# Down products of the feed-forwards in the seven-product block scheme, and 1/rms of the up branch moved behind them

## Chip, cores and metric

The kernel runs on one core of one Trainium2 chip. The metric is the device time of one execution in microseconds; a comparison takes the median of several runs. Shorter is better.

## What is computed

One sequence of 512 tokens with 1024 features passes a first block (pooling, latent attention, memory attention, a mixture of experts), then a second block of two layers over 528 tokens (16 meta tokens are put in front). The change is in the second block's feed-forwards, two to a layer, four in all:

```python
def rms_norm_2(x, g):
    xf = x.astype(jnp.float32)
    y = xf * lax.rsqrt(jnp.mean(xf * xf, axis=-1, keepdims=True) + EPS)
    return (y * g.astype(jnp.float32)).astype(x.dtype)

def swiglu(h, w_in, w_out):
    gate, up = jnp.split(h @ w_in, 2, axis=-1)
    return (jax.nn.silu(gate) * up) @ w_out
...
    for l in range(DEPTH_2):
        h = h + 0.5 * swiglu(rms_norm_2(h, ffn1_norm[l]), ffn1_w_in[l], ffn1_w_out[l])
        h = h + hybrid_mixer(rms_norm_2(h, mix_norm[l]), w_in[l], sink_a[l], rpb_b[l], qnorm_c[l], knorm_c[l],
                             w_branch[l], w_out[l], pos, row, col)
        h = h + 0.5 * swiglu(rms_norm_2(h, ffn2_norm[l]), ffn2_w_in[l], ffn2_w_out[l])
    return rms_norm_2(h, final_norm)[:, META:]
```

The hidden width is 2816, that is 22 units of 128 columns. All is fp32 accuracy: every operand is split into a high part in fp32r and a low part (the rest), and a product is three matmuls, high x high, high x low, low x high.

## The kernel before

Features lie on the partitions and tokens along the free axis: X holds 8 chunks of 128 features by 528 tokens (512 in the last feed-forward). A feed-forward goes through its 22 units in groups of 8, 8 and 6. For a group, `unit_pair` first makes the gate and up columns, alternating: a *pair* is two units of gate (even number) or the same two of up (odd), over all 1024 features. A pair is a 2 x 2 block product, (two column blocks) x (two feature halves) x (two token halves), done with seven block products in place of eight. They are named after the combination of weight blocks that each reads and run in the order A11, S1, S2, A12, S3, S4, A22. Each has four slices of 128 features and twelve matmuls of 264 columns (256 in the last feed-forward): for each slice high x high and high x low, then the four with the low weights. The activation combinations are seven *variants*, made once for each feed-forward (`fast_hi`, `fast_lo`).

What lies between the products holds their order together. A11 fills the bank EDGE; ScalarE copies it to the bank W (L1769, "W copy"); S1 fills V, and ScalarE keeps it in SBUF as `fifth_product` (L1784, "fifth"). S2 adds to EDGE; VectorE then makes EDGE + fifth in bank Q (L2798, `q_begun`, called q), and only then may S3 add to EDGE. After S3 VectorE makes EDGE + fifth again (L2809, `v_added`, called v), and only then may A22 run. A12, S3 with v, S4 and A22 finish the corners C11, C22, C12 and C21 of the result. `scale_corner` (L2766) multiplies a corner, by 1/rms (gate) or by the kept silu (up); ScalarE takes silu of the gate corner (L1754), or copies the up corner as the high part of the hidden unit (L1756); `take_corner` multiplies silu by 1/rms once more (L2775), for the up branch, or makes the low part (L2773). So 1/rms of both branches lies on the hidden units.

Beside this, each pair prepares the weights of the next: SyncE loads 1 MB (`load_pair`, two buffers by parity, sent when the last low part of the pair before has been made), GpSimd makes the sum S1 (L3120) and four low parts (L3132), VectorE the differences S2 (L2711), S3 (L2708) and S4 (L2714), each 128 x 512, and three low parts (L2719), ScalarE the seven high parts (L1701). Every engine runs its instructions in the written order; `settle` is a drain of VectorE.

Then the group's down products: for each of the 8 output chunks a plain product over its units (L1327 and L1332), into two accumulators in turn; the weights come as panels, split by ScalarE (L1423) and GpSimd (L3104) two panels ahead, and `add_to_x` (L2302) adds half of the result to X. In the last group the next stage's work on the finished chunk follows at once: `mixer_chunk` (gain, high and low part L2757, square, sum of squares L2746) in front of the mixer, `operand_chunk` (the seven variants L2729, L2732, L2734 with high and low parts, L1706 and L2724, and squares) in front of the next layer, squares alone at the end. In the first feed-forward X still lacks the first block's final norm, which `invert_final` (L3062) and `scale_final` (L3067) put on behind the first group's pairs.

## Time and profile before

| | |
|---|---|
| median of 3 runs | 3572.75 us (3572.55 to 3584.01) |
| span of the profiled execution, first to last instruction | 3578.6 us; no other time of it is recorded, it lies 5.9 above the median |
| TensorE busy | 3406.9 us, 95% |
| VectorE, ScalarE, GpSimd busy | 1850.0, 1445.3, 1515.0 us |
| mean granted clock of TensorE | 0.983 of full speed |

A busy share of an engine is a mean over stages that differ; the feed-forwards' matmul lines (L1276, L1327, L1332) hold 37% of the chain of work that ended last. In the rows below PE is TensorE's matmul, DVE is VectorE, ACT is ScalarE, POOL is GpSimd. The duration of a row contains the tail that overlaps with the next instruction of its engine, so back-to-back instructions start closer together than their durations say.

### The profile page before, as it was taken

What the parts mean: (1) busy time and instruction counts of PE and PEld (TensorE: products, weight loads), DVE (VectorE), ACT (ScalarE), POOL (GpSimd) and SP (SyncE); (2) the same over time, 40 slices, a digit from 0 to 9 for tenths busy, and PEclk for the clock granted to TensorE, in tenths of its full rate; (3) what the DMA queues carried; (4) which work ended last, traced back from release to release, by engine and by line L of the source; (5) the groups of instructions that cost most, each with busy time, mean ns of one, the idle gap of its engine ahead of it and who ended that gap; (6) DMA issues with size and microseconds to landing.
All of it is one profiled execution on the core that took longest, in us unless ns stands there. A gap on an engine that the chain in (4) does not pass through costs nothing.

```text
span 3578.6 us, 62840 instructions
## 1 busy us (share of the span) xinstructions
PE 3406.9 (95%) x23756; PEld 2924.5 (82%) x23756; DVE 1850.0 (52%) x3698; ACT 1445.3 (40%) x2684; POOL 1515.0 (42%) x1180
## 2 busy tenths in 40 slices
PE   8999998999599999999999999999999999999998
PEld 6776876333299998989899999999997888779997
DVE  4645446111475466142648564756464335567546
ACT  4334222011353346243635453645345335445433
POOL 3331442233165552323135565556542334156554
PEclk9999998999899999999999999999999999999999
DMA  3211224998332221222113232223221222032321
GB/s 123 79 58 36 94 93 177 363 356 346 123 107 95 85 76 60 88 82 83 42 60 118 89 113 89 90 95 107 91 79 45 97 79 89 25 114 99 107 101 65
DMA packets 102210, 386.19 MB, mean 108 GB/s; under 512 B 22800, under 2 KB 23632, under 8 KB 83920
## 3 DMA queue, kind: packets, MB, share of 16 engines
q1 hardware_dynamic: 84032, 363.63, 28.5%
q10 hardware_dynamic: 4112, 10.78, 0.9%
q0 software_dynamic: 13824, 8.44, 0.8%
q8 instruction: 166, 2.72, 0.3%
q14 instruction: 76, 0.62, 0.1%
HBM read 433.09 MB, written 16.78 MB: 126 GB/s over the span
## 4 chain that ended last, share of the span: by engine, by line
PE 80%; DVE 7%; issue 6%; POOL 2%; ACT 2%; DMA 1%; DVEq 1%; SPq 0%; POOLq 0%; ACTq 0%
PE ps L1276 24%; PE ps L758 14%; PE ps L1327 9%; PE ps L762 7%; PE ps L774 5%; PE ps L1332 4%; PE ps L1123 4%; PE ps L904 3%; PE ps L922 2%; PE ps L1133 2%; POOL w_lo L3104 2%; PE ps L891 2%; DMA e_w_lo<-in_wexp,cs 1%; DVE fast_lo L2724 1%; DVEq L1956 1%
## 5 line engine op out<-in xcount | busy, mean ns | idle before, releaser
L3104 POOL TENSOR_TENSOR w_lo<-raw,w_hi 128x512 fp32r<-128x512 f32 (+2 forms) x640 | 819.1, 1301 | 1410.4 <-ACT w_hi L1423 1410.3
L1423 ACT ACTIVATE w_hi<-raw 128x1024 fp32r<-128x1024 f32 (+2 forms) x320 | 328.9, 1028 | 986.7 <-PE ps L762 473.0
L758 PE MATMUL ps<-hid_hi,w_hi 128*128 128x264 f32 (+2 forms) x1392 | 365.1, 318 | 0.2 <-ACT w_hi L1423 0.2
L758 PE MATMUL ps<-hid_lo,w_hi 128*128 128x264 f32 (+2 forms) x1392 | 362.2, 316 | 0.0
L1276 PE MATMUL ps<-fast_hi,front_hi 128*128 128x264 f32 (+1 forms) x1056 | 274.5, 290 | 34.7 <-DVE fast_lo L2724 25.7
L1327 PE MATMUL ps<-h_hi,w_hi 128*128 128x264 f32 (+1 forms) x1232 | 283.5, 300 | 0.0
L1327 PE MATMUL ps<-h_lo,w_hi 128*128 128x264 f32 (+1 forms) x1232 | 283.2, 299 | 0.0
L1276 PE MATMUL ps<-fast_lo,front_hi 128*128 128x264 f32 (+1 forms) x1056 | 272.9, 289 | 0.0
L758 PEld LDWEIGHTS ps<-hid_hi,w_hi 128*128 128x128 f32 x1392 | 230.7, 188 | 19.8 <-issue 1.0
L758 PEld LDWEIGHTS ps<-hid_lo,w_hi 128*128 128x128 f32 x1392 | 230.9, 188 | 17.2
L2302 DVE SCALAR_TENSOR_TENSOR X<-ps,X 128x528 f32<-128x528 f32 (+1 forms) x96 | 67.5, 703 | 325.8 <-PE ps L1332 325.6
L1276 PEld LDWEIGHTS ps<-fast_hi,front_hi 128*128 128x128 f32 x1056 | 203.9, 193 | 37.8 <-DVE fast_lo L2724 17.0
L762 PE MATMUL ps<-hid_hi,w_lo 128*128 128x264 f32 (+2 forms) x1392 | 232.9, 317 | 0.8 <-POOL w_lo L3104 0.8
L762 PEld LDWEIGHTS ps<-hid_hi,w_lo 128*128 128x128 f32 x1392 | 199.6, 188 | 19.5 <-POOL w_lo L3104 1.2
L3132 POOL TENSOR_TENSOR front_lo<-merged,front_hi 128x512 fp32r<-128x512 f32 x132 | 204.2, 1561 | 12.8 <-ACT front_hi L1701 12.8
L1276 PEld LDWEIGHTS ps<-fast_lo,front_hi 128*128 128x128 f32 x1056 | 203.7, 193 | 0.4 <-issue 0.2
L1327 PEld LDWEIGHTS ps<-h_hi,w_hi 128*128 128x128 f32 x1232 | 197.0, 188 | 7.7 <-DVE h_lo L2773 0.2
L1327 PEld LDWEIGHTS ps<-h_lo,w_hi 128*128 128x128 f32 x1232 | 196.7, 188 | 7.3
L1332 PE MATMUL ps<-h_hi,w_lo 128*128 128x264 f32 (+1 forms) x1232 | 184.0, 299 | 0.0
L1276 PE MATMUL ps<-fast_hi,front_lo 128*128 128x264 f32 (+1 forms) x1056 | 174.2, 288 | 0.0
L1332 PEld LDWEIGHTS ps<-h_hi,w_lo 128*128 128x128 f32 x1232 | 165.4, 188 | 7.5
L1276 PE MATMUL ps<-fast_hi,back_lo 128*128 128x264 f32 (+1 forms) x1056 | 170.1, 283 | 0.0
(469 smaller groups left out, 8398.3 us busy)
## 6 DMA issues: line engine op xcount, KB each, us to landing
raw<-in_w SPq DMA_DIRECT2D x270, 512.0 KB, 3.3
qb<-in_wp SPq DMA_DIRECT2D x44, 1024.0 KB, 4.8
e_hid_hi<-in_wexp SPq DMA_DIRECT2D x24, 1024.0 KB, 7.4
e_hid_lo<-in_wexp SPq DMA_DIRECT2D x24, 1024.0 KB, 10.4
merged<-in_wp SPq DMA_DIRECT2D x44, 512.0 KB, 3.2
cs<-in_wp SPq DMA_DIRECT2D x44, 512.0 KB, 4.1
merged<-in_wexp SPq DMA_DIRECT2D x16, 1024.0 KB, 7.0
e_h_lo<-in_wexp SPq DMA_DIRECT2D x16, 1024.0 KB, 9.6
```

Source lines behind the costliest of these rows:

```text
L758: pe.matmul(ps[:, 2 * b + bank, 0:m], wh, v[:, at:at + m], start=(k == 0 and i == 0), stop=False)
L762: ins = pe.matmul(ps[:, 2 * b + bank, 0:m], wl, ah[:, at:at + m], start=False, stop=k == last)
L774: ins = pe.matmul(ps[:, 2 * b + bank, 0:m], u, v[:, at:at + m], start=(k == 0 and i == 0), stop=(k == last and i == 2))
L891: ins = pe.matmul(scores_of(shape, t, h)[:, col:col + n], s.query(h), rhs, start=True, stop=True)
L904: ins = pe.transpose(turned_of(shape, h)[:, P * m:P * (m + 1)], slot_of(shape, t, h)[:, col:col + P], ident)
L1123: ins = pe.matmul(ps[CAP * e:CAP * (e + 1), to, :], x_at[:, P * k + CAP * e:P * k + CAP * (e + 1)], weights[e][:, cols], start=k == 0, sto ...
L1276: return pe.matmul(out, weights[:, P * k:P * (k + 1)], acts[:, k, cols], start=opening, stop=last, skip_group_check=not one.opens)
L1327: pe.matmul(ps[:, 2 * b + bank, 0:m], w(slot, k)[0], v[:, col:col + m], start=(k == 0 and i == 0), stop=False)
L1332: ins = pe.matmul(ps[:, 2 * b + bank, 0:m], w(slot, k)[1], acts[k][0][:, col:col + m], start=False, stop=k == units - 1)
L1423: act.activation(w_hi[:, slot, 0:width * P], raw[:, slot, 0:width * P], ACT.Copy).then_inc(hi_done, 1)
L3104: ins = pool.tensor_tensor(w_lo[:, slot, cols], raw[:, slot, cols], w_hi[:, slot, cols].bitcast(F32), ALU.subtract)
L3132: pool.tensor_tensor(lo_at(i), src, hi_at(i).bitcast(F32), ALU.subtract).then_inc(pair_lo_pool, 1)
```

## The change

The units go in groups of 6, 8 and 8, and a list (`PLAN`) holds for each group its gate and up pairs, and then four down pairs: two output chunks by two halves of the group's units by two token halves, with the same seven products, three or four slices deep. A feed-forward has 34 pairs in place of 22; the down panels are gone, the pair's 1 MB load is padded with zeros where it is three slices deep.

The hidden units must now exist as seven variants. VectorE writes the up corners times silu into `staged`, then variant 0; GpSimd makes three more (`variants`, in `pair_work`); ScalarE and VectorE make their high and low parts in three instructions each (`hidden_high`, `hidden_low`), placed in the following pair. The first down pair of a group takes the last slice of each product last and waits for it (`late`). Silu goes straight to SBUF, and nothing multiplies it by 1/rms; a corner of a down pair is multiplied by 1/rms (`corner_rooted`), drained, and added to X, half a chunk at a time. The next stage's chunks of the last group are done two at a time in the pair behind (`chunks`). `invert_final` and `scale_final` stand at the start of the first group's down pairs. The loads of `masks` and `near` stand behind the first feed-forward, as `masks` now holds the root of the first block's final norm.

```diff
-GROUPS = (8, 8, 6)
-LAST_UNITS = GROUPS[-1]
-PAIRS = N_FF
+GROUPS = (6, 8, 8)
+GATE, UP, DOWN = "gate", "up", "down"
+PLAN = []
+for _g, _units in enumerate(GROUPS):
+    PLAN += [(_kind, _g, _j) for _j in range(_units // 2) for _kind in (GATE, UP)]
+    PLAN += [(DOWN, _g, _j) for _j in range(DC // 2)]
+PAIRS = len(PLAN)
...
+            def unit_pair(number, n, first, behind):
...
+                late = kind == DOWN and j == 0
+                made = 3 * (units_ready(number) - 1)
...
+                        if late:
+                            pe.wait_ge(hid_ready, made)
...
+                    early = deep - 1 if late else deep
+                    for k in range(early):
+                        part(k, hi, False, one.opens and k == 0)
+                        part(k, hi, True)
...
+                    for k in range(early):
+                        ins = part(k, lo, False, False, k == deep - 1)
+                    if late:
+                        pe.wait_ge(hid_ready, made + {A11: 1, S1: 1, S2: 2, A12: 3, S3: 2, S4: 3, A22: 3}[i])
+                        part(early, hi, False)
+                        part(early, hi, True)
+                        ins = part(early, lo, False, False, True)
                     ins.then_inc(product_done, 1)
...
+            def hidden_high(number, part, m):
+                u, (v, count) = unit_pair_of(number), VARIANTS[part]
+                if part == 0:
+                    act.wait_ge(t_one, u + 1)
+                    if in_tail(number):
+                        act.wait_ge(product_done, 7 * (number + 1))
+                else:
+                    act.wait_ge(t_rest, 2 * u + part)
+                act.activation(hidden(number, PLAN[number % PAIRS][2], v, count, m, False), flat(v_staged(m)[:, v + (v > 0):v + (v > 0) + count, :]),
+                               ACT.Copy).then_inc(hid_hi_done, 1)
...
+            def corner(number, one, m):
+                act.wait_ge(corner_scaled, 4 * unit_pair_of(number) + one + 1)
                 at = corner_at(number, one, m)
-                if number % 2 == 0:
-                    act.activation(at, at, ACT.Silu).then_inc(corner_acted, 1)
-                else:
-                    act.activation(unit_part(h_hi, j, one, m), at, ACT.Copy).then_inc(corner_acted, 1)
-            def ffn(step, n=L, load_layer=None):
+                act.activation(silu_at(one, m), at, ACT.Silu).then_inc(corner_taken, 1)
...
+                for i, (kind, g, j) in enumerate(PLAN):
+                    number = PAIRS * step + i
+                    first, more = i == 0, chained(number)
+                    before = PLAN[i - 1][0] if i else None
+                    closes = g == len(GROUPS) - 1 and kind == DOWN
+                    if before == UP:
+                        hidden_high(number - 1, 0, m)
+                    act.wait_ge(product_done, 7 * number + A11 + 1)
+                    if number:
+                        act.wait_ge(corner_taken, 4 * (number - 1) + C11 + 1)
+                    act.activation(ps[:, W_BANK, 0:m], ps[:, bank_of(number, EDGE), 0:m], ACT.Copy).then_inc(w_begun, 1)
...
+                    if before == UP:
+                        hidden_high(number - 1, 1, m)
+                        hidden_high(number - 1, 2, m)
+                    if before == GATE:
+                        corner(number - 1, C21, m)
+                    if closes and j:
+                        chunks(number - 1)
+                    if i:
+                        pair_high(number, A22)
+                    if more:
+                        pair_high(number + 1, A11)
...
-            act.dma_start(masks[:, :], tables[:, COLUMNS["band"][0]:COLUMNS["band"][0] + COLUMNS["band"][1]])\
-               .then_inc(table_in, 16)
...
+            def hidden_low(number, part, m):
+                (v, count), k = VARIANTS[part], PLAN[number % PAIRS][2]
+                ve.wait_ge(hid_hi_done, 3 * unit_pair_of(number) + part + 1)
+                ve.tensor_tensor(hidden(number, k, v, count, m, True), flat(v_staged(m)[:, v + (v > 0):v + (v > 0) + count, :]),
+                                 hidden(number, k, v, count, m, False).bitcast(F32), ALU.subtract).then_inc(hid_ready, 1)
...
+            def corner_begun(number, one, m):
                 row, half, _, behind = CORNER[one]
+                kind = PLAN[number % PAIRS][0]
                 ve.wait_ge(product_done, 7 * number + behind + 1)
                 at = corner_at(number, one, m)
-                by = silu_at(one, m) if number % 2 else inverse[:, half * m:(half + 1) * m]
-                ve.tensor_tensor(at, at, by, ALU.mult).then_inc(corner_scaled, 1)
-            def take_corner(number, j, one, m):
+                if kind == GATE:
+                    ve.tensor_tensor(at, at, inverse[:, half * m:(half + 1) * m], ALU.mult).then_inc(corner_scaled, 1)
+                elif kind == UP:
+                    if one == C11:
+                        ve.wait_ge(corner_taken, 4 * number)
+                    ve.tensor_tensor(staged_at(one, m), at, silu_at(one, m), ALU.mult).then_inc(corner_taken, 1)
+                    if one == C12:
+                        v = v_staged(m)
+                        settle()
+                        ve.tensor_tensor(v[:, 0, :], v[:, 2, :], v[:, 1, :], ALU.subtract).then_inc(t_one, 1)
+                else:
+                    corner_rooted(number, one, m)
+                    settle()
+                    x = X[:, chunks_of(number)[row], L - 2 * m + half * m:L - 2 * m + (half + 1) * m]
+                    ve.scalar_tensor_tensor(x, at, 0.5, x, ALU.mult, ALU.add).then_inc(corner_taken, 1)
+            def corner_rooted(number, one, m):
                 half = CORNER[one][1]
-                ve.wait_ge(corner_acted, 4 * number + one + 1)
                 at = corner_at(number, one, m)
-                if number % 2:
-                    ins = ve.tensor_tensor(unit_part(h_lo, j, one, m), at, unit_part(h_hi, j, one, m).bitcast(F32), ALU.subtract)
-                else:
-                    ins = ve.tensor_tensor(silu_at(one, m), at, inverse[:, half * m:(half + 1) * m], ALU.mult)
-                ins.then_inc(corner_taken, 1)
-            def ffn(step, n=L):
+                ve.tensor_tensor(at, at, inverse[:, half * m:(half + 1) * m], ALU.mult)
...
+                    if kind == DOWN and step == 0 and g == 0:
+                        if j == 0:
+                            invert_final()
+                        for d in chunks_of(number):
+                            scale_final(d)
+                    if closes and j == 0:
+                        ve.memset(merged[:, 0, :], EPS * D / P)
+                    if before is not None:
+                        corner_begun(number - 1, C21, m)
+                    if before == UP:
+                        hidden_low(number - 1, 0, m)
+                    settle()
+                    if more:
+                        pair_sum(number + 1, S2)
+                    if before == UP:
+                        hidden_low(number - 1, 1, m)
+                        hidden_low(number - 1, 2, m)
+                    if closes and j:
+                        chunks(number - 1)
+                    if first:
+                        ve.wait_ge(root_ready, step + 1)
+                    ve.wait_ge(product_done, 7 * number + S2 + 1)
+                    ve.wait_ge(fifth_kept, number + 1)
+                    settle()
+                    ve.tensor_tensor(ps[:, Q_BANK, 0:m], edge, fifth_product[:, 0:m], ALU.add).then_inc(q_begun, 1)
...
+                        corner_begun(number, C11, m)
+                    ve.wait_ge(product_done, 7 * number + S3 + 1)
+                    ve.tensor_tensor(v_at, edge, fifth_product[:, 0:m], ALU.add).then_inc(v_added, 1)
...
+                    settle()
+                    corner_begun(number, C22, m)
...
+                    corner_begun(number, C12, m)
+                    if more:
+                        pair_low(number + 1, S4)
...
+            def variants(number, m):
+                u, v = unit_pair_of(number), v_staged(m)
+                pool.wait_ge(t_one, u + 1)
+                pool.tensor_tensor(v[:, 3:5, :], v[:, 7:8, :].to_broadcast([P, 2, m]), v[:, 0:3:2, :], ALU.subtract).then_inc(t_rest, 1)
+                pool.wait_ge(corner_taken, 4 * number + C21 + 1)
+                pool.wait_ge(t_rest, 2 * u + 1)
+                pool.tensor_tensor(v[:, 5, :], v[:, 6, :], v[:, 3, :], ALU.subtract).then_inc(t_rest, 1)
...
+                pair_lows(number, (A12,))
+                if number % PAIRS and PLAN[number % PAIRS - 1][0] == UP:
+                    variants(number - 1, m)
+                pair_lows(number, (A22,))
...
+            for j in range(DC // 2):
+                def down(k, d, high):
+                    return block_of(w2, at + half * high + k, P * order[2 * j + d])
+                fast.append(blocks(down, half))
```

## Rows read from the trace of the kernel before

**Rows 1.** Stretches: us, busy us (count) of each engine, clock, DMA share, GB/s
```profile
2019.62:2066.29 46.67, 46.67 (x387) 46.67 (x386) 7.20 (x13) 8.74 (x10) 20.05 (x16) 1.00 0.23 75
2066.29:2148.42 82.13, 82.13 (x674) 82.13 (x674) 61.40 (x124) 46.03 (x102) 54.98 (x41) 1.00 0.32 113
...
2256.69:2291.70 35.01, 35.01 (x288) 34.81 (x287) 26.56 (x39) 21.87 (x33) 18.05 (x16) 1.00 0.24 76
...
3346.07:3425.47 79.40, 79.40 (x673) 79.40 (x673) 62.87 (x123) 45.97 (x102) 53.93 (x40) 1.00 0.33 117
3425.47:3469.73 44.26, 44.26 (x195) 36.06 (x194) 7.49 (x14) 8.58 (x11) 20.70 (x17) 1.00 0.23 75
```

**Rows 2.** Timeline of TensorE: first matmuls of A12 and A22 of one pair
```profile
2091.05 0.29 PE L1276 MATMUL ps<-fast_hi,fourth_hi 128*128 128x264 f32 x1
...
2095.46 0.29 PE L1276 MATMUL ps<-fast_hi,sixth_hi 128*128 128x264 f32 x1
```

**Rows 3.** Timeline of VectorE in the same pair: start, us, instruction
```profile
2091.32 0.44 DVE L2798 TENSOR_TENSOR ps<-ps,s_all 128x264 f32<-128x264 f32 x1 [1.56 <-PE ps L1276]
2091.67 1.02 DVE L2708 TENSOR_TENSOR ps<-merged 128x512 f32<-128x512 f32 x1
...
2093.99 0.43 DVE L2766 TENSOR_TENSOR ps<-ps,kv 128x264 f32<-128x264 f32 x1
2094.33 0.43 DVE L2809 TENSOR_TENSOR ps<-ps,s_all 128x264 f32<-128x264 f32 x1
2094.85 0.44 DVE L2766 TENSOR_TENSOR ps<-ps,kv 128x264 f32<-128x264 f32 x1
...
2097.18 0.43 DVE L2766 TENSOR_TENSOR ps<-ps,kv 128x264 f32<-128x264 f32 x1
```

**Rows 4.** Timeline of ScalarE, a high part of weights in the next pair
```profile
2099.15 0.63 ACT L1701 ACTIVATE sixth_hi<-cs 128x512 fp32r<-128x512 f32 x1
```

**Rows 5.** Timeline of GpSimd, the sum S1 and the wait ahead of it
```profile
2095.77 1.29 POOL L3120 TENSOR_TENSOR merged<-qb 128x512 f32<-128x512 f32 x1 [1.92 <-DMA qb<-in_wp]
```

**Rows 6.** Groups by line and shape: busy us, mean ns of one, idle before
```profile
L2708 DVE TENSOR_TENSOR ps<-qb 128x512 f32<-128x512 f32 x44 | 55.3, 1258 | 0.0
...
L2746 DVE TENSOR_TENSOR merged<-merged,s_all 128x528 f32<-128x528 f32 x32 | 37.4, 1170 | 3.0
...
L2757 DVE SCALAR_TENSOR_TENSOR hid_lo<-X,p,hid_hi 128x528 fp32r<-128x528 f32 x16 | 16.9, 1057 | 13.3 <-ACT hid_hi L1738 13.3
...
L2724 DVE TENSOR_TENSOR fast_lo<-merged,fast_hi 128x528 fp32r<-128x528 f32 x20 | 15.2, 758 | 2.0 <-ACT fast_hi L1706 1.8
...
L3067 DVE SCALAR_TENSOR_TENSOR X<-X,p,merged 128x512 f32<-128x512 f32 x8 | 6.9, 864 | 0.1
...
L3062 DVE RECIPROCAL merged<-merged 128x512 f32<-128x512 f32 x1 | 3.3, 3344 | 0.0
```

**Rows 7.** Timeline of VectorE: two additions into X, two chunks apart
```profile
2271.61 0.70 DVE L2302 SCALAR_TENSOR_TENSOR X<-ps,X 128x528 f32<-128x528 f32 x1
...
2280.68 0.70 DVE L2302 SCALAR_TENSOR_TENSOR X<-ps,X 128x528 f32<-128x528 f32 x1
```

**Rows 8.** Whom line 1276 waited for: us, times
```profile
  DVE s_all L2775: 16.8, 8
```

**Rows 9.** Timeline of TensorE at the third feed-forward's start, after idle times
```profile
2294.15 0.36 PE L1276 MATMUL ps<-fast_hi,front_hi 128*128 128x264 f32 x1 [2.29 <-DVE fast_lo L2724]
...
2310.24 0.39 PE L1276 MATMUL ps<-fast_hi,front_hi 128*128 128x264 f32 x1 [1.95 <-DVE s_all L2775]
```

**Rows 10.** The chain of waits ahead of the second of these: start, us
```profile
2306.49 0.44 DVE ps L2766
...
2309.84 0.35 DVE s_all L2775
```

**Rows 11.** Stretches behind such idle times, columns as in rows 1
```profile
1948.00:1952.00 4.00, 4.00 (x23) 4.00 (x22) 2.04 (x5) 2.65 (x7) 2.31 (x2) 0.60 0.03 3
2310.24:2314.00 3.76, 3.76 (x18) 3.76 (x19) 2.60 (x6) 3.00 (x7) 1.51 (x2) 0.55 0.03 7
```

493 lines of the change are left out of this document (216 added, 277 removed).

## The prediction

> **What bounds the kernel now.** I read the busy shares first, then the stretches, then one pair engine by engine, then every idle stretch of TensorE. In a stretch of eight pairs and in the down stretches on either side TensorE is busy for the whole length [rows 1]; the reader should see that nothing is left over there. 82.13 us for 672 matmuls is 0.1222 us each, so a product of twelve takes 1.467 us and a pair of seven 10.27. A down stretch of eight units takes 46.67 us for 384 matmuls, one of six 35.01 for 288 [rows 1]. The feed-forwards therefore lose time only where TensorE waits, and in the steady part it doesn't.
>
> The next thing to see is how near VectorE is to making it wait. The sum I call q (L2798) may start only when S2 is done, and v (L2809), five operations behind q, must be done before A22 may start. q starts at 2091.32, v at 2094.33 and ends 0.43 later, 2094.76; A22 starts at 2095.46 [rows 2, 3]. That is 0.7 us, and with the signal 0.6 of margin, in a pair with a short S3 difference (1.02 us); that operation's mean is 1.26 [rows 3, 6].
>
> **What it removes.** Matmuls of the down products: per group of eight units 384 become 4 x 84 = 336, of six 288 become 252. At the pair's 0.1222 a group of eight goes from 46.67 to 41.06 (5.6 saved), one of six from 35.01 to 30.8 (4.2). In the last feed-forward 192 matmuls of 512 columns take 44.26; 336 at 79.40/672 = 0.1182 take 39.7 (4.55 saved), and a group of six three quarters of that, 33.2, against 29.8 (3.4) [rows 1]. Sum: 6 x 5.6 + 3 x 4.2 + 2 x 4.55 + 3.4 = **58.8 us**.
>
> The four gate operations of VectorE that multiply silu by 1/rms go too. In steady pairs that buys nothing, but at the start of each feed-forward TensorE stands about 2 us waiting for them (16.8 us in eight waits, which count its weight loads and its matmuls apart [rows 8]; 1.95 in the one shown [rows 9]): C22 is scaled at 2306.49, and its last operation, queued behind two reciprocals and five operations of the next pair, comes at 2309.84 [rows 10]. Now ScalarE's silu, some 0.4 us behind the scaling, releases TensorE. What is late next is the copy into the W bank, which ScalarE's order puts behind the silu of C12; I give 1.2 us back of 1.95, four times (between 0 and 1.95). After this gap the granted clock stood at 0.55 over 3.76 us, half level (1.2 GHz) for most of it, about 1.7 us lost, and the second feed-forward shows the same [rows 11]. Gain 4 x 1.2 + 2 x 1.7 = **8.2 us**. ScalarE's split of down panels and GpSimd's low parts also go, at no gain: the down stretches had cover for them.
>
> **What it adds.** TensorE's stalls, per place. VectorE's starts lie 0.34 us apart for corner operations, 0.52 with a drain between [rows 3].
>
> *Ordinary down pairs, eight units.* C11 was one operation between q and v; now it is a multiplication, a drain and an addition into X, 0.52 more. With a short S3 the 0.6 margin just covers it; with the mean it is 0.15 to 0.3 over. I take 0.2 x 12 = 2.4 (0 to 5).
>
> *Ordinary down pairs, six units.* Three products last 3.30 instead of 4.40, the operations on 384 columns shrink by a quarter, the others do not: q at 0.27, v about 3.3 later, 0.43, a release: 4.0 against 3.3. 0.6 x 9 = 5.4 (three feed-forwards).
>
> *First down pair of a group.* A11's last slice needs the low part of variants 0 and 1. C12 of the pair before ran 0.26 us past the end of its pair (2097.18 [rows 3]; the pair ended at 2096.92); freed of two takes and with an early silu it comes perhaps 0.8 sooner, then drain, variant 0, a low part and C21: to about +1.2. The low part reads two SBUF operands; GpSimd is then at the next variants (its 512 columns take 1.29 [rows 5]), and such operations of VectorE show 1.26 or 1.28 us instead of 0.7 when the two run together [rows 6]. It is done at about +2.3, against +1.1 when TensorE has finished the earlier slices: 1.2 us, plus 0.4 for a q now held by ScalarE (three high parts queued ahead of fifth): 1.6 x 8 = 12.8 (0.7 to 2.2 each). With six units, where less work covers: 2.8 x 3 = 8.4.
>
> *Gate pairs behind an up pair.* The same variants are ready in time, but their low parts stand ahead of q and their high parts ahead of fifth on ScalarE (two high parts of hidden units, then two copies of 0.63 [rows 4]): q at 5.3 into the pair instead of 4.67, needed by 5.87; v at its limit. 0.2 x 32 = 6.4 (0 to 0.5 each).
>
> *First feed-forward, first group.* The inversion (3.34) and two scalings (0.86 each [rows 6]) stand ahead of C21, on which the hidden units hang. In the old order they stood ahead of additions with an accumulator to spare. First pair +7.4; the other three +1.8 each, two scalings beside what six units cost anyway: 12.8.
>
> *Last groups.* VectorE must now do the next stage's chunks between S2 of the next pair and q. In front of the mixers that is two times 1.06 + 1.17 us [rows 6], some 4.2, from +3.0 to +7.2, against a q at 4.67 with 1.2 of margin that the drain spends at v: 2.5, 2.5 and, in a last pair that prepares no successor, 1.4, twice: 12.8. In the second feed-forward a couple of chunks took 9.07 us [rows 7]; without two additions into X and one hidden copy about 6.9, from ScalarE's +2.0: q at 8.85, stall 3.45, then 0.45 at v: 3.9 x 3 = 11.7. In the last one two squares: 1.5. GpSimd idles in these places because the high part of A22 stands behind the chunks on ScalarE; that costs no more, its reader being late as well.
>
> *Clock.* Stalls of 2 us and more: half level followed a gap of 1.95 and not one of 2.29 [rows 9, 11]. Some four of ten closing stalls and the 7 us stall at up to 1.7, part of it absorbed by VectorE: 6 (0 to 20).
>
> The Trainium skill, "TensorE: Matmul & The Clock Gate", section "A second HAM failure mode: psum-queue depth-cycling", speaks against the change: where matmul groups are broken by frequent short idling, the clock goes to and fro between its levels, and the throughput falls though the matmuls look the same. By that rule nearly all of the 24 stalls at first and closing pairs would cost a fall; by the rows above only part do. It makes the second rival.
>
> *The rest.* The two table loads moved behind the first feed-forward are queued on ScalarE ahead of the rotation tables: 1 once. The final squares and the memset ahead of C21: 1. Pair loads: 34 instead of 22 per feed-forward, fewer panels; GpSimd already waits 1.92 us for a load [rows 5] with its reader 1.6 later, and the stretched pairs leave as much: 0. The seam into the mixers and the one between the layers: TensorE needs chunk 7 five slices later than VectorE has it, and the last couple's chain is as long as before: 0.
>
> Stalls: 2.4 + 5.4 + 12.8 + 8.4 + 6.4 + 12.8 + 12.8 + 11.7 + 1.5 + 6 + 2 = **82.2 us**. Against 58.8 + 8.2 = 67.0: **15 us longer**. The profiled execution spans 3578.6 us, 5.9 above the median of the runs shown, 3572.75; I add to the median: 3588.
>
> **Rivals.** *VectorE and GpSimd don't get in each other's way (faster).* Ahead of q the GpSimd subtractions may have ended whenever VectorE wants its second SBUF operand. For it: the S3 difference shows 1.02 here, and 0.7 is the least that other SBUF operations took; against it: its mean of 1.26. Then q and v come 0.3 to 0.5 earlier everywhere: gate pairs 0, eight-unit pairs 0, first pairs 0.9 and 2.0, six-unit pairs 0.2, closing pairs 0.5 less each, clock falls halved: 30 us less, 3558. It decides once the S3 difference takes under 0.8 us in most down pairs.
>
> *Most stalls drop the clock (slower still).* For it: two starts out of four show it after a gap of 2 us [rows 11]; against: 2.29 us passed without. 24 stalls at 1.7, instead of 6 in all, with a quarter absorbed: +25, 3613.
>
> *Even.* The first and closing stalls as sized, but each absorbs a part of the next, since VectorE catches up while TensorE stands; 15 us less, 3573.
>
> **Chances.** Forecast 0.42 (3578 to 3600, a small part of it within 0.3%), clock 0.13, even 0.22, no contention or less work on the path 0.23. A measurement of this kernel tells about 0.3%, 11 us, from no change. Faster 0.23, same 0.27, slower 0.50. The range reaches from half the no-contention case to the clock case: 3545 to 3616.
>
> **What would show it.** Down matmuls 0.122 apart, 84 or 63 to a pair: right on the saving. TensorE's longest waits should be for q (in last groups 1.5 to 3.5 us each), for the low parts of hidden units (1 to 3 us, 12 times, some 7 in the first group) and for v in six-unit pairs (0.6); the wait at L2775 of 1.95 should be gone. VectorE should be near 85% busy in down stretches, where it was 15%. The prediction fails if down pairs follow each other at 10.27 us, if first pairs start without a wait, or if clock at half level fills more than 20 us of the feed-forwards.

## The result, and the profile after

The changed kernel takes 3677.3 us (median of four runs, 3674.1 to 3685.5) against 3576.4 for the kernel before beside it: a ratio of 1.0287, with a 95% interval of 1.0267 to 1.0307. It is 101 us slower, where 15 were forecast, and lies above the range.

The windows of the changed kernel, with the columns of [rows 1], show a gate pair behind an up pair, an up pair, another gate pair, the third and fourth down pairs of eight units, the third closing pair of the same feed-forward, and the 3.74 us behind one wait in a gate pair:

```profile
2077.99:2092.25 14.26, 12.06 (x87) 11.84 (x85) 10.17 (x16) 7.50 (x15) 10.70 (x8) 0.88 0.20 75
2092.25:2102.51 10.26, 10.26 (x86) 10.26 (x85) 7.27 (x14) 5.08 (x11) 6.40 (x6) 1.00 0.29 104
2102.51:2116.75 14.24, 12.03 (x87) 11.82 (x85) 9.70 (x16) 7.01 (x14) 10.74 (x8) 0.88 0.23 75
...
2171.85:2192.44 20.59, 20.59 (x170) 20.59 (x169) 16.35 (x34) 9.55 (x18) 13.96 (x11) 1.00 0.28 103
...
2311.78:2326.91 15.13, 12.02 (x87) 11.80 (x86) 14.02 (x27) 8.79 (x16) 7.96 (x6) 0.89 0.20 70
...
2110.76:2114.50 3.74, 3.73 (x18) 3.74 (x19) 2.96 (x6) 1.26 (x3) 3.10 (x3) 0.55 0.69 219
```

The two down pairs take 10.3 us each with TensorE busy throughout: the saving of matmuls is there. The two gate pairs shown take 14.2, where TensorE had nothing left over before [rows 1]; they are of the dearer kind (the 32 pairs of this sort lose 1.2 to 5.9 us each, with a median of 1.9). TensorE stands still for 2.2 us of that, and behind the gap the granted clock is 0.55 for 3.74 us, near its lower level (1.2 GHz).

To see where the time is, I take for each pair the time from its first matmul to the next pair's first, less its 84 matmuls (63 in down pairs of six units) at 0.1222 us, or 0.1182 in the last feed-forward. What remains is the pair's *loss*. The losses sum to 195.7 us: 82.0 in the 32 gate pairs behind an up pair, 94.5 in down pairs (42.5 of it in the twelve first pairs of a group, 34.0 in other closing pairs), 13.5 in the first pairs of the feed-forwards and 5.9 in up pairs, most of it in the second pairs. In the kernel before, the first two pairs of the four feed-forwards lost 30.5 us and the others next to nothing. 195.7 - 30.5 - 58.8 (the matmuls saved) = 106 us, and the feed-forwards are longer by 106 (395.9 + 776.1 + 372.1 from first to last matmul, the two in the middle taken together, against 367.4 + 723.3 + 347.2). Outside them the two profiled executions differ by 7 us the other way.

Whom the pairs' matmuls and weight loads waited for, added up over the changed kernel (us, times; PE and PEld count apart):

```profile
  DVE ps L2907: 178.9, 106
  DVE fast_lo L2804: 43.9, 5
  DVE ps L2918: 36.8, 62
  DVE k_lo L2798: 21.4, 16
  DVE k_lo_a L2798: 16.9, 8
```

L2907 is q, L2918 v, and L2798 a low part of hidden units. The wait for silu times 1/rms [rows 8] is gone. Now the second of the two gate pairs above, engine by engine. It begins at 2102.51; q, at 2091.32 in a pair that begins at 2086.65, was 4.67 us into it before [rows 2, 3]:

```profile
2101.93 1.58 POOL L3209 TENSOR_TENSOR merged<-merged,cs 128x512 f32<-128x512 f32 x1 [2.48 <-DMA cs<-in_wp]
2103.47 1.78 POOL L3221 TENSOR_TENSOR fourth_lo<-qb,fourth_hi 128x512 fp32r<-128x512 f32 x1
2105.21 1.77 POOL L3227 TENSOR_TENSOR staged<-staged 128x528 f32<-128x528 f32 x1
2107.13 0.76 POOL L3230 TENSOR_TENSOR staged<-staged 128x264 f32<-128x264 f32 x1
...
2107.02 0.65 ACT L1770 ACTIVATE h_hi<-staged 128x528 fp32r<-128x528 f32 x1 [2.46 <-POOL staged L3227]
2107.92 0.87 ACT L1770 ACTIVATE h_hi<-staged 128x792 fp32r<-128x792 f32 x1 [0.26 <-POOL staged L3230]
...
2109.73 0.37 ACT L1861 ACTIVATE s_all<-ps 128x264 f32<-128x264 f32 x1
...
2107.69 0.76 DVE L2798 TENSOR_TENSOR h_lo<-staged,h_hi 128x528 fp32r<-128x528 f32 x1 [1.89 <-ACT h_hi L1770]
2108.82 0.98 DVE L2798 TENSOR_TENSOR h_lo<-staged,h_hi 128x792 fp32r<-128x792 f32 x1 [0.37 <-ACT h_hi L1770]
2110.27 0.44 DVE L2907 TENSOR_TENSOR ps<-ps,s_all 128x264 f32<-128x264 f32 x1 [0.47 <-ACT s_all L1861]
...
2110.76 0.59 PE L1357 MATMUL ps<-fast_hi,third_hi 128*128 128x264 f32 x1 [2.21 <-DVE ps L2907]
```

GpSimd comes to the sum S1 (L3209) only when the pair load has landed, then takes a low part of 1.78 us, and reaches the variants (L3227) 2.7 us into the pair. ScalarE makes the two later high parts of the hidden units, two copies of weights, and only then the fifth product (L1861), at 7.2. q follows at 7.76. VectorE's two low parts are short here (0.76 and 0.98 us); they come late because the high parts do.

In all 32 pairs S1 waits for the load of the next pair. Where that lands late, the variants begin late: 1.15 to 3.70 us into the pair, and q some 5.0 to 5.8 us behind them.

### The profile page after: what moved, and what is told of

The parts are those of the page before. It is cut to its first block, busy times and chain, and to the rows that moved or that the text cites. A ratio compares the mean times of both kernels' runs of the same rounds, so it can differ in the third digit from the quotient of the medians.

```text
span 3677.8 us, 64886 instructions
## 1 busy us (share of the span) xinstructions
PE 3390.9 (92%) x23756; PEld 2909.8 (79%) x23756; DVE 2232.0 (61%) x4194; ACT 1597.6 (43%) x2976; POOL 1743.2 (47%) x1316
## 4 chain that ended last, share of the span: by engine, by line
PE 58%; POOL 12%; DVE 9%; issue 9%; DMA 5%; ACT 3%; DVEq 3%; SPq 0%; POOLq 0%; ACTq 0%
PE ps L1357 16%; PE ps L830 14%; PE ps L834 7%; PE ps L846 5%; PE ps L1195 4%; DMA cs<-in_wp 4%; PE ps L976 2%; DVEq L2030 2%; PE ps L994 2%; POOL fourth_lo L3221 2%; PE ps L1205 2%; POOL merged L3209 2%; POOL front_lo L3221 2%; POOL w_lo L3193 2%; POOL back_lo L3221 2%
## 5 line engine op out<-in xcount | busy, mean ns | idle before, releaser
L3193 POOL TENSOR_TENSOR w_lo<-raw,w_hi 128x512 fp32r<-128x512 f32 (+1 forms) x448 | 577.6, 1311 | 1113.6 <-ACT w_hi L1482 1113.4
L1482 ACT ACTIVATE w_hi<-raw 128x1024 fp32r<-128x1024 f32 (+1 forms) x224 | 233.8, 1045 | 636.0 <-PE ps L834 475.5
L3221 POOL TENSOR_TENSOR front_lo<-merged,front_hi 128x512 fp32r<-128x512 f32 (+1 forms) x204 | 306.5, 1516 | 34.4 <-ACT front_hi L1760 34.4
L2113 DVE TENSOR_TENSOR t<-ps,kv 128x528 f32<-128x528 f32 (+1 forms) x56 | 39.3, 701 | 217.5 <-PE ps L834 217.5
L830 PE MATMUL ps<-h_hi,w_hi 128*128 128x512 f32 (+1 forms) x464 | 162.2, 369 | 4.8 <-DVE X L2374 2.5
L830 PE MATMUL ps<-h_lo,w_hi 128*128 128x512 f32 (+1 forms) x464 | 160.9, 366 | 0.0
L1562 ACT ACTIVATE s_all<-s_all,weigh 128x288 f32<-128x288 f32 (+5 forms) x204 | 121.7, 597 | 83.7 <-DVE weigh L2225 56.3
L3209 POOL TENSOR_TENSOR merged<-qb 128x512 f32<-128x512 f32 (+1 forms) x68 | 86.1, 1266 | 146.7 <-DMA qb<-in_wp 121.7
L3221 POOL TENSOR_TENSOR back_lo<-qb,sixth_hi 128x512 fp32r<-128x512 f32 (+1 forms) x68 | 103.6, 1523 | 107.6 <-ACT sixth_hi L1760 107.6
L1357 PEld LDWEIGHTS ps<-fast_hi,back_lo 128*128 128x128 f32 x1056 | 150.7, 195 | 0.0
```

The source lines that it names most:

```text
L830: pe.matmul(ps[:, 2 * b + bank, 0:m], wh, v[:, at:at + m], start=(k == 0 and i == 0), stop=False)
L1357: return pe.matmul(out, weights[:, P * k:P * (k + 1)], acts, start=opening, stop=last, skip_group_check=not one.opens)
L1482: act.activation(w_hi[:, slot, 0:width * P], raw[:, slot, 0:width * P], ACT.Copy).then_inc(hi_done, 1)
L1562: act.activation(out, out, ACT.Exp, bias=top, scale=-1.0, accum_out=total).then_inc(p_exp, 1)
L3193: ins = pool.tensor_tensor(w_lo[:, slot, cols], raw[:, slot, cols], w_hi[:, slot, cols].bitcast(F32), ALU.subtract)
L3209: pool.tensor_tensor(s_one_at(number), pair_raw(number, 1), pair_raw(number, 3), ALU.add).then_inc(s_one, 1)
```

## The experiments

**1. q first.** In gate pairs, the two later parts of the hidden units go behind what the pair itself needs, on both engines; in down pairs they stay where they were. The first of the two below is ScalarE's, the second VectorE's (the code cuts of this section are shortened).

```diff
-  if before == UP:                       # ahead of fifth
+  if before == UP and kind == GATE:      # behind fifth
       hidden_high(number - 1, 1, m); hidden_high(number - 1, 2, m)
-  if before == UP:                       # ahead of q
+  if before == UP and kind == GATE:      # behind C22
       hidden_low(number - 1, 1, m); hidden_low(number - 1, 2, m)
```

> In gate pairs behind an up pair, ScalarE's two later high parts of the hidden units stand behind the fifth product's copy instead of ahead of it, and VectorE's two later low parts behind C22 instead of ahead of q. Theory T (what holds these pairs is q, and q is late because parts of hidden units that nobody needs yet stand ahead of it): the loss of these 32 pairs, 82 us in the changed kernel, falls below 12 us, and the time by some 70 us, to 3607. Rival L (the pair loads and GpSimd's row of work are the bound in these pairs; q only shows it first): the wait moves to v or to a low part that GpSimd makes, 30 to 50 us of the 82 stay, time 3627 to 3657.

Measured: 3619.8 us, 1.0127 (1.0102 to 1.0152) of the kernel before. The gate pairs behind an up pair lose 18.3 us instead of 82.0, and the clock stands at half level for 42.0 us in the pairs instead of 75.4. In a pair that begins at 2078.2 q is on time (4.7 us in), held by the product alone:

```profile
2081.36 0.39 ACT L1861 ACTIVATE s_all<-ps 128x264 f32<-128x264 f32 x1
...
2082.90 0.44 DVE L2910 TENSOR_TENSOR ps<-ps,s_all 128x264 f32<-128x264 f32 x1 [0.43 <-PE ps L1357]
```

Theory T holds in the main: 64 of the 82 us go, with the loads and GpSimd's order as they were. It was to be under 12 us that stay, and 70 us of time, where 57 were measured. What stays is mostly a wait for v (13.0 us, in 14 waits of the matmuls of these pairs); that much of rival L came true.

**2. Variants first**, on GpSimd alone; the hidden parts stay ahead of q.

```diff
+  if ...: variants(number - 1, m)
   pair_lows(number, (A12,))
-  if ...: variants(number - 1, m)
```

> GpSimd makes the later variants of the up pair ahead of the low part of A12 of the running pair; everything else as in the changed kernel, so the hidden units' parts still stand ahead of q. Theory T1 (the prediction was wrong because it took the variants for ready in time; they wait in GpSimd's queue): the variants come about 1.5 us sooner, q then some 5.0 us into the pair, and the 82 us of the 32 gate pairs fall to 10 to 30: time down by 50 to 70. Rival R1 (the order on ScalarE and VectorE is enough to make q late, also with variants in time): the loss falls by less than 20 us. Rival L: it falls by about 25, and the low part of A12 becomes a wait of its own.

Measured: 3669.5 us, 1.0267 (1.0244 to 1.0290). The gate pairs lose 82.5 us, as before the edit. A pair that begins at 2114.2:

```profile
2114.50 1.33 POOL L3227 TENSOR_TENSOR staged<-staged 128x528 f32<-128x528 f32 x1 [0.37 <-DVE staged L2856]
2115.97 1.04 POOL L3230 TENSOR_TENSOR staged<-staged 128x264 f32<-128x264 f32 x1
2116.97 1.75 POOL L3221 TENSOR_TENSOR fourth_lo<-qb,fourth_hi 128x512 fp32r<-128x512 f32 x1
2118.69 1.75 POOL L3221 TENSOR_TENSOR back_lo<-qb,sixth_hi 128x512 fp32r<-128x512 f32 x1
...
2118.86 0.37 ACT L1861 ACTIVATE s_all<-ps 128x264 f32<-128x264 f32 x1
...
2117.48 3.80 DVE L2798 TENSOR_TENSOR h_lo<-staged,h_hi 128x528 fp32r<-128x528 f32 x2
2121.38 0.44 DVE L2907 TENSOR_TENSOR ps<-ps,s_all 128x264 f32<-128x264 f32 x1
```

The variants do come early and ScalarE begins the fifth product 4.7 us into the pair, in time. But VectorE's two low parts, 0.76 and 0.98 us in the changed kernel, take 3.80 us while GpSimd makes low parts of its own, and q is at 7.2 again. T1 alone falls: with the variants in time a second holder appears, and R1 was right that the order is enough, though it is VectorE's.

**3. Both,** the edits of the first and the second.

> Both edits. Theory T: as with q first alone, within 8 us, for once q is not held by the parts, the place of the variants matters only where they are needed, at the first down pair of a group. If both orders hold something on their own, it is 10 us or more below the better of the two.

Measured: 3616.9 us, 1.0119 (1.0091 to 1.0147); gate pairs behind an up pair lose 10.8. The time is within 8 us of the first experiment's, as theory T has it.

**4. 1/rms onto silu again**, with the down corners as one addition.

```diff
   pair_sum(number + 1, S2)
+  if before == GATE: silu_rooted(number - 1, C12, m); silu_rooted(number - 1, C21, m)
...
   corner_begun(number, C22, m)
+  if kind == GATE: silu_rooted(number, C11, m)
   pair_low(number + 1, S3)
+  if kind == GATE: silu_rooted(number, C22, m)
...
-  corner_rooted(number, one, m); settle()         # down corners
   ve.scalar_tensor_tensor(x, at, 0.5, x, ALU.mult, ALU.add)
```

> Undoes one part of the change: 1/rms is multiplied onto silu again, by four operations of VectorE in each pair of gate and up, and a down corner is one addition into X instead of a multiplication, a drain and an addition. Theory: in down pairs the third operation between q and v is what makes six-unit pairs and closing pairs late, so these lose 10 to 16 us less; the gate pairs behind an up pair stay at 82 (their four operations stand behind q), and the first gate pairs of a step get 4 to 8 us back on top: time 3 to 12 us below the changed kernel. Rival: with q already late, the two operations on silu between C22 and the end of a gate pair delay the low parts of the next pair: the time rises by 10 us or more.

Measured: 3673.9 us, 1.0274 (1.0254 to 1.0294). Down pairs lose 72.6 us instead of 94.5, and gate pairs behind an up pair 48.8, but up pairs 58.5 instead of 5.9. An up pair that begins at 2504.5:

```profile
2504.97 0.42 DVE L2866 TENSOR_TENSOR s_all<-s_all,kv 128x264 f32<-128x264 f32 x1
...
2506.78 1.58 DVE L2785 TENSOR_TENSOR ps<-merged,qb 128x512 f32<-128x512 f32 x1
2508.27 2.96 DVE L2866 TENSOR_TENSOR s_all<-s_all,kv 128x264 f32<-128x264 f32 x2
2511.31 0.44 DVE L2909 TENSOR_TENSOR ps<-ps,s_all 128x264 f32<-128x264 f32 x1
```

The two operations on silu read two operands in SBUF and take 2.96 us together ahead of q, where another one, in the first row, took 0.42. Down pairs lose 22 us less (94.5 - 72.6), but that is not the price of the multiplication there: 15.5 of it is in first pairs, which wait for hidden parts, and only 5 in six-unit and closing pairs, where 10 to 16 were expected. In the seventh experiment, where up pairs stall less, the first pairs gain nothing. The small change of the sum was as expected, its parts were not.

**5. VectorE's half of the first experiment,** the second half of the code cut shown there.

> Only VectorE's order of the first experiment: in gate pairs behind an up pair the two later low parts of the hidden units stand behind C22; ScalarE's and GpSimd's orders are those of the changed kernel. Theory V (these two low parts, 3.80 us in the second experiment's trace, are what makes q late; ScalarE is ready in time or nearly): the 82 us of the 32 pairs fall to 15 to 30, time down by 45 to 55 from the changed kernel. Rival A (ScalarE's two later high parts ahead of the fifth product hold q just as long): the loss falls by less than 20 us.

Measured: 3695.6 us, 1.0338 (1.0304 to 1.0373); gate pairs lose 88.1. Rival A holds. The fifth product, behind the late variants and their high parts, holds q by itself (a pair that begins at 2088.3):

```profile
2094.93 0.37 ACT L1861 ACTIVATE s_all<-ps 128x264 f32<-128x264 f32 x1
...
2095.46 0.44 DVE L2907 TENSOR_TENSOR ps<-ps,s_all 128x264 f32<-128x264 f32 x1 [2.99 <-ACT s_all L1861]
```

**6. The second experiment with GpSimd's low parts cut short** in the gate pairs behind an up pair.

```diff
+  if i in (A12, A22) and kind_of(number) == GATE and kind_of(number - 1) == UP:
+      low, src, high = low[:, 0:64], src[:, 0:64], high[:, 0:64]
   pool.tensor_tensor(low, src, high.bitcast(F32), ALU.subtract)
```

> The second experiment (variants ahead of the low part of A12, hidden parts still ahead of q), with GpSimd's low parts of A12 and A22 computed on 64 columns of 512 in the gate pairs behind an up pair; the other columns keep what stood in the buffers, so the output is not the reference's. Theory C (VectorE's two low parts take 3.80 us because GpSimd subtracts in SBUF at the same time): they take 1.6 to 2.0, and the 82 us of the gate pairs fall below 30. Rival W (they take that long for their own 528 and 792 columns): they stay above 3 us and the loss above 65.

Measured: 3620.4 us, 1.0113 (1.0077 to 1.0150); the gate pairs lose 23.1 instead of 82.5. The same two low parts of VectorE, in a pair that begins at 2099.35:

```profile
2102.62 1.72 DVE L2798 TENSOR_TENSOR h_lo<-staged,h_hi 128x528 fp32r<-128x528 f32 x2
2104.53 0.44 DVE L2907 TENSOR_TENSOR ps<-ps,s_all 128x264 f32<-128x264 f32 x1 [0.20 <-ACT s_all L1861]
```

1.72 us instead of 3.80, with the same 528 and 792 columns: theory C. The edit also gives GpSimd some time, so not all of the 59 us need come from these two; their durations stand by themselves.

**7. 1/rms onto silu, behind v**, on the third experiment; the rest as in the fourth.

```diff
-  if before == GATE: silu_rooted(number - 1, C12, m); silu_rooted(number - 1, C21, m)   # ahead of q
...
   ve.tensor_tensor(v_at, edge, fifth_product[:, 0:m], ALU.add)
+  if before == GATE: silu_rooted(number - 1, C12, m); silu_rooted(number - 1, C21, m)
```

> On the third experiment (both orders): 1/rms goes back onto silu as in the fourth, but the two operations of the gate's C12 and C21 stand in the up pair behind v instead of ahead of q. Theory (in the fourth experiment the 58 us of the up pairs came from these two operations' place ahead of q, while the down pairs lost 27 us less): up pairs lose under 10 us, first down pairs 15 less than in the third experiment, other six-unit pairs 3 less: time 3595 to 3603. Rival (VectorE has no room for the four operations wherever they stand): up and gate pairs lose 15 us or more on top, time 3610 or above.

Measured: 3627.2 us, 1.0151 (1.0116 to 1.0185). Up pairs lose 20.6 instead of 7.7, gate pairs behind them 24.0 instead of 10.8; closing pairs gain 8 and six-unit pairs 6, but first down pairs lose 5 more. The rival holds: neither of the two places tried is cheap for these operations.

**8. Three moves on top of that:** the scaling of the first feed-forward spread over its gate and up pairs, the squares of closing pairs behind the fifth product (ScalarE) and v (VectorE), and in first down pairs S1's early slices ahead of A11's last.

```diff
+  if step == 0:
+      if i in (1, 2): invert_final(i - 1)          # one half each
+      for d in {3: (0, 1), 4: (2, 3), 5: (4, 5), 7: (6,), 8: (7,)}.get(i, ()): scale_final(d)
...
   ve.tensor_tensor(v_at, edge, fifth_product[:, 0:m], ALU.add)
+  for d, width in held: add_squares(d, width)      # left out ahead of q
```

> On top of the seventh experiment: the inversion and the scalings of the first feed-forward spread over its first up and gate pairs, the squares of closing pairs on ScalarE and VectorE behind the fifth product and behind v, and in first down pairs TensorE does the early slices of S1 before the last slice of A11. Theory (each of these places loses what it shows): other six-unit pairs of the first feed-forward 8 us less, its first down pair 4 less, closing pairs 8 to 12 less, first down pairs 5 less: 25 to 30 below the seventh, 3570 to 3578, level with the kernel before. Rival (VectorE is full in these pairs and the work only shows up at the next wait): less than 12 us below the seventh.

Measured: 3621.5 us, 1.0118 (1.0082 to 1.0154). First down pairs lose 34.1 instead of 50.5 and closing ones 20.6 instead of 26.1, but gate and up pairs 14 more. The time is 6 us lower, within the spread of the runs: the rival.

**9. C11 of down pairs behind v**, on the third experiment.

```diff
-  corner_begun(number, C11, m)
+  if kind != DOWN: corner_begun(number, C11, m)
   ve.tensor_tensor(v_at, edge, fifth_product[:, 0:m], ALU.add)
+  if first or kind == DOWN: corner_begun(number, C11, m)
```

> On the third experiment: in down pairs VectorE takes C11 (multiplication, drain, addition into X) behind v instead of ahead of it. Theory (v is the second thing that holds down pairs, as the prediction's terms for six-unit and closing pairs say): other six-unit pairs, 15 us in the third experiment, lose 3 to 5 less, closing pairs, 34 us, 4 to 8 less, first pairs 2 less: time 3603 to 3608. Rival (these pairs lose only at q): within 4 us of the third experiment.

Measured: 3614.1 us, 1.0109 (1.0085 to 1.0133), 3 us from the third, which these runs don't resolve. Six-unit pairs stay at 15.3, closing pairs go from some 34 to 36.9, and first pairs from 45.0 to 34.1. Whom the matmul line waited for, in the third experiment and in this one (us, times, counted as above; the first line of each is q, the second v):

```profile
  DVE ps L2910: 50.0, 29
  DVE ps L2921: 39.0, 59
...
  DVE ps L2910: 80.5, 47
  DVE ps L2922: 5.2, 16
```

The edit does take away the wait for v, so v did hold these pairs: in the changed kernel the other six-unit pairs wait 6.7 us for it, ten times. But C11, taken later, only makes the next q late, and the sum stays. That is not the rival, which had them lose at q alone, though its time came true.

**10. The next group's first gate pair ahead of a group's down pairs.**

```diff
-  PLAN += [(_kind, _g, _j) for _j in range(_units // 2) for _kind in (GATE, UP)]
+  PLAN += [(_kind, _g, _j) for _j in range(_units // 2) for _kind in (GATE, UP)][1 if _g else 0:]
+  if _g + 1 < len(GROUPS):
+      PLAN += [(GATE, _g + 1, 0)]
   PLAN += [(DOWN, _g, _j) for _j in range(DC // 2)]
```

> On the ninth experiment: the first gate pair of the second and third unit group is done between the last up pair of the group before and its down pairs, so that the hidden units of a group have one pair's time to be made. Theory (the first down pair waits because its newest hidden units hang on the up pair right ahead of it): the 31 us of the eight first down pairs of the first and second groups fall below 10, of which 5 to 7 are the scaling in the first feed-forward, and the clock's half level goes with some of them: time 20 to 26 us below the ninth. Rival (the wait moves to the gate pair in between, which is now a pair behind an up pair, or to the up pair behind the down pairs): these lose 10 us or more, and the time falls by less than 12.

Measured: 3617.0 us, 1.0103 (1.0066 to 1.0140). The eight first down pairs lose 8 us instead of 25, and a first down pair now runs without a wait (second row; the gate pair ahead of it is the first):

```profile
2134.49:2145.18 10.69, 10.53 (x87) 10.32 (x85) 9.41 (x14) 7.11 (x14) 9.55 (x7) 1.00 0.22 71
...
2145.18:2155.39 10.21, 10.21 (x87) 10.21 (x85) 9.45 (x16) 5.23 (x11) 7.21 (x5) 1.00 0.36 133
```

The mechanism is right, but the gate pairs, the first of each feed-forward apart, lose 22.2 instead of 13.8, the last group's first pairs 12 instead of 9, the first gate pairs and up pairs 3 more, and the time stays: the rival, for the sum.

**11. All of these moves but 1/rms onto silu:** on the tenth experiment, the moves of the eighth, the early slices of S1 in the last group alone.

> On the tenth experiment: the inversion and scalings of the first feed-forward spread over its pairs ahead of the down pairs, the squares of closing pairs behind the fifth product on ScalarE and behind C22 on VectorE, and in the last group's first down pair TensorE does the early slices of S1 before the last slice of A11. Theory (each place loses what it shows, 20 to 30 us together): 3555 to 3565, 0.2 to 0.5% faster than the kernel before. Rival (VectorE is full there and the moved work shows at the next wait): less than 10 us below the tenth, level with or slower than the kernel before.

Measured: 3599.0 us, 1.0086 (1.0053 to 1.0120): 18 below the tenth by the medians, though the runs of the two overlap (3597.6 to 3616.3 and 3595.4 to 3621.7); between the two expectations, and still slower than the kernel before. First down pairs lose 10.1 in all; closing pairs 40.1, 24 of it in the second feed-forward.

**12. The chunks in front of the mixers at the end of their pair.**

```diff
+  ends = closes and j in (1, 2) and step % 2 == 0
-  if closes and j: chunks(number - 1)              # ahead of q
+  if closes and j and not ends: chunks(number - 1)
...
   pair_low(number + 1, S4)
+  if ends: chunks(number - 1)
```

> On the eleventh experiment: in the second and third closing pair of the feed-forwards in front of the mixers, the two chunks of the pair before are taken at the pair's end, on ScalarE behind the high parts of S1 and S2, on VectorE behind the last low part, instead of ahead of the fifth product and of q. Theory (what these pairs lose, 7 to 8 us in each of the two feed-forwards, half of it with the clock at half level, is q held by the chunks): they lose under 2 us in each, the half-level time of their third pairs goes, and the time falls by 10 to 14, to 3585 to 3589, 0.3 to 0.5% above the kernel before. Rival (VectorE has too much to do in these pairs, wherever it stands): the wait goes to the next pair's q or to the fourth pair, and the time falls by less than 5.

Measured: 3605.9 us, 1.0093 (1.0071 to 1.0115). The second closing pairs in front of the mixers lose nothing now (1.0 each in the eleventh), the third ones 6.8 and 7.5, as before the move (6.7 and 6.4), and the fourth ones 1.8 and 1.9, which lost nothing. VectorE across the start of a third one, which begins at 1313.87:

```profile
1315.90 0.77 DVE L2874 SCALAR_TENSOR_TENSOR hid_lo<-X,p,hid_hi 128x528 fp32r<-128x528 f32 x1 [0.18 <-issue]
1316.76 1.62 DVE L2863 TENSOR_TENSOR merged<-merged,s_all 128x528 f32<-128x528 f32 x1
1318.31 1.79 DVE L2874 SCALAR_TENSOR_TENSOR hid_lo<-X,p,hid_hi 128x528 fp32r<-128x528 f32 x1
1320.19 1.59 DVE L2863 TENSOR_TENSOR merged<-merged,s_all 128x528 f32<-128x528 f32 x1
...
1323.54 0.44 DVE L2947 TENSOR_TENSOR ps<-ps,s_all 128x264 f32<-128x264 f32 x1
```

The four operations of the chunks (L2874, L2863) take 5.8 us, without an idle moment, and q stands behind them. The wait goes to the fourth pair too, and no time is won: so far the rival. But the amount of work alone isn't it. The first takes 0.77 us; the other three take 1.59 to 1.79 beside three low parts of GpSimd. One pair later, with GpSimd idle, all four take 0.71 to 0.77, 3.1 together:

```profile
1316.52 1.30 POOL L3271 TENSOR_TENSOR back_lo<-qb,sixth_hi 128x512 fp32r<-128x512 f32 x1 [1.10 <-ACT sixth_hi L1769]
1317.79 3.44 POOL L3271 TENSOR_TENSOR front_lo<-merged,front_hi 128x512 fp32r<-128x512 f32 x2
...
1332.50 0.71 DVE L2863 TENSOR_TENSOR merged<-merged,s_all 128x528 f32<-128x528 f32 x1
1333.12 0.76 DVE L2874 SCALAR_TENSOR_TENSOR hid_lo<-X,p,hid_hi 128x528 fp32r<-128x528 f32 x1
```

So the place does matter, by what GpSimd does there.

## Why the prediction was wrong

**The matmuls saved: right.** 10.3 us for an ordinary down pair of eight units, where 10.27 was forecast. **The starts of the feed-forwards: right in kind**, a gain of 12 where 8.2 was forecast (30.5 against 13.5 in first gate pairs and some 5 in the first up pairs).

**The step that failed: "Gate pairs behind an up pair".** 0.2 x 32 = 6.4 us forecast, 82.0 measured; this is 76 of the 86 us between forecast and result. The sentence that was wrong is "the same variants are ready in time", with "q at 5.3 into the pair" behind it. The order of the hidden parts, ahead of fifth and of q, was seen, but the queue in front of the variants was put at nothing: GpSimd begins them 2.7 us into the pair shown (1.15 at the least), behind S1, which waits for a load, and a low part. From them two chains lead to q, at 7.76: ScalarE's high parts and then the fifth product; and VectorE's low parts. In the changed kernel both are late because the variants are, and the low parts themselves are short. With the variants early they are not: beside GpSimd's low parts they take 3.80 us, and hold q by themselves. Taking away the first chain alone (experiment 2) or VectorE's low parts alone (5) gives back nothing; taking both from q's path (1, 3), or the first together with the stretching (6), gives back 59 to 71 us. Part of the 82 us is the clock, at half level for 37.5 us of these pairs, so about 19.

**First down pairs of eight units: too small.** 12.8 forecast, 25.2 measured. (Of the "1.26 or 1.28 us" behind that price, [rows 6] show only the first.) Of six units 8.4 forecast, 9.0 measured in the three feed-forwards without the scaling. Experiment 10 shows the mechanism: with one pair more in between, these waits go.

**Closing pairs: too small.** 26.0 forecast, 34.0 measured. **Six-unit pairs and the scaling: somewhat too small**, 5.4 + 12.8 = 18.2 forecast and 24.8 measured (16.4, and 8.4 in the first feed-forward's first pair). That v holds the six-unit pairs was right: 0.6 us in each of nine was forecast (5.4), and of the 7.7 us that those nine lose 4.4 are waits for v, seven of them. **Ordinary pairs of eight units: right**, 2.4 and 1.6. VectorE, forecast near 85% busy in down stretches, was 86% busy in the down pairs.

**The clock.** The forecast gave it 6 us, and named as its own refutation more than 20 us of half level in the feed-forwards. Pairs spend 75.4 us there against 28.8 before, so some 23 us more are lost, contained in the losses above. The kernel before was over that mark already, so the sign as stated could not tell the two apart. The rule behind the second rival, that most of the 24 first and closing stalls would bring a fall, did not come true either: 24 us of half level in the down pairs lose about 12 us, at the 1.7 us of [rows 11] some 7 falls. The Trainium skill, "TensorE: Matmul & The Clock Gate", section "A second HAM failure mode: psum-queue depth-cycling", is borne out in kind (the clock goes to and fro between its levels), not in number; half of the time at half level, 37.5 us, was in gate pairs that the forecast took to be nearly whole.

**The rivals.** No contention is refuted: in the changed kernel the S3 difference has medians of 0.87 and 1.06 us by operand, and of the 45 in down pairs 10 take under 0.8; experiment 6 shows the price. In the even case each stall was to absorb a part of the next; the first and closing pairs lost more than they were sized at, not less, though experiment 4 shows something like it: where up pairs stall, gate pairs lose 33 us less.

No version here beats the kernel before. The best, experiment 11, stands at 1.0086. Its pairs lose 110.5 us; to be level they may lose 30.5 + 58.8 = 89. The largest part of it, 40.1 us, is in closing pairs, where VectorE is busy for 80 to 92% of the pairs that stall, a part of that stretched by GpSimd. Whether the next stage's work there could go to another engine, or to where GpSimd is idle, wasn't tried.

## What to carry to other kernels

A change that trades matmuls for elementwise work must be priced at the engine that takes the work, in the pairs where it runs, at the durations that operations have while the neighbours run. When work for later is queued ahead of what the running step needs, move it behind first, on every engine at once: with two chains of nearly equal length, mending either alone shows nothing, and a single experiment would have acquitted both. When an edit changes nothing, look at whom the engine now waits for: in experiments 2 and 9 what was aimed at did go, and something else held the engine for as long. Where TensorE was without a gap, a wait can cost nearly twice its length: behind one of 2.21 us, 3.74 us at a clock of 0.55 lost another 1.7.

## What the runs showed of the hardware

VectorE and GpSimd stretch each other by more than I had priced. An operation of VectorE with two operands in SBUF (S1 less A11 here) takes from 0.70 to 1.85 us at 512 columns in one kernel (the least of the row below is of its eight with 384 columns); min, median and max in ns, of the changed kernel:

```profile
L2785 DVE TENSOR_TENSOR ps<-merged x68: 566/1632/1848, 979.2 to 3641.8; 128x512 f32<-128x512 f32 x60, 128x384 f32<-128x384 f32 x8
```

One with an operand in PSUM, such as q, doesn't move:

```profile
L2907 DVE TENSOR_TENSOR ps<-ps,s_all x136: 432/442/442, 985.2 to 3655.4; 128x264 f32<-128x264 f32 x102, 128x256 f32<-128x256 f32 x34
```

GpSimd pays too: a low part of the same size has a median of 1.29 us in one place of the pair and of 1.55 in another:

```profile
L3221 POOL TENSOR_TENSOR fourth_lo<-cs,fourth_hi x68: 1009/1294/1316, 989.9 to 3647.9; 128x512 fp32r<-128x512 f32 x60, 128x384 fp32r<-128x384 f32 x8
L3221 POOL TENSOR_TENSOR back_lo<-qb,sixth_hi x68: 1263/1547/1949, 978.8 to 3643.0; 128x512 fp32r<-128x512 f32 x60, 128x384 fp32r<-128x384 f32 x8
```

The Trainium skill, "SBUF — State Buffer", section "Who interferes with whom", has this as an exclusive lock on a shared port: a VectorE instruction with two SBUF inputs contends with a GpSimd instruction that reads SBUF. The trace agrees (3.80 us for two low parts beside GpSimd's full ones, 1.72 beside its short ones). So, as an estimate, such an operation is priced at its own time plus up to one of GpSimd's: the longest above, 1.85 us, lies below 0.70 + 1.29.
